# One weight panel issued ahead of the constants, another panel loaded in two transfers, in a one-core transformer kernel

## What was changed

Panel 0 is issued in front of the constants and the small pieces; panels 1 to 3 stay behind them. Panel 3 is loaded by two transfers of one row block (1 MB) each: the first counts on the slot's semaphore, the second on `extra_in`, for which TensorE waits before the matmuls of the second row block. The later wait on `extra_in` is raised by 16 accordingly.

```diff
             def load_ada(j):
                 g, jj = j // 4, j % 4
+                if j == 3:
+                    dst = at("ada", j, 2, 2048)
+                    load("ada", j, dst[:, 0:1, :], w_ada[:, 6:7, 0:2048])
+                    sp.dma_start(dst[:, 1:2, :], w_ada[:, 7:8, 0:2048]).then_inc(s["extra_in"], 16)
+                    return
                 load("ada", j, at("ada", j, 2, 2048), w_ada[:, 2 * jj:2 * jj + 2, 2048 * g:2048 * g + 2048])
...
+            load_ada(0)
             sp.dma_start(const[:, :], A["shape_const"]).then_inc(s["const_loaded"], 16)
             for piece in PIECES[:EARLY]:
                 sp.dma_start(*row_piece(*piece)).then_inc(s["early_loaded"], 16)
-            for j in range(4):
+            for j in range(1, 4):
                 load_ada(j)
...
                 for kk in range(2):
                     k = 2 * jj + kk
+                    if j == 3 and kk:
+                        pe.wait_ge(s["extra_in"], 16)
                     for q in range(4):
...
-                        pe.wait_ge(s["extra_in"], 32)
+                        pe.wait_ge(s["extra_in"], 48)
```

## The program it belongs to

```python
cond = jax.nn.silu(c)                              # 1024 values
mod = (cond @ w_ada[l] + b_ada[l])[:, None, :]     # w_ada: 1024 x 6144, float32
sh1, sc1, gt1, sh2, sc2, gt2 = jnp.split(mod, 6, axis=-1)
h = rmsnorm(x, g_norm_mix[l]) * (1.0 + sc1) + sh1  # x: 256 x 1024
c_q, c_kv, k_pe, dil, gates = jnp.split(h @ w_in[l], split_at, axis=-1)
```

## Where the time went without the edit

| | before |
|---|---|
| time, median of 3 runs | 2386.7 us (2386.51 to 2388.38) |
| profiled execution, its time / its span | 2384.55 us / 2382.9 us |
| busy share PE / DVE / ACT | 87% / 49% / 18% |
| bytes moved | 668.95 MB, mean 281 GB/s |
| granted TensorE clock, mean | 0.933 |

### Its profile

The page is one execution under the profiler, slowest core; times in us unless marked ns, Lnnn a source line. Parts: engine busy times, 40 slices in busy tenths (PEclk is TensorE's granted clock), DMA queues, the critical chain, the costliest instruction groups (busy, mean ns, idle before and its releaser), DMA issues. The chain is left out here.

```text
span 2382.9 us, 30126 instructions
## 1 busy us (share of the span) xinstructions
PE 2075.6 (87%) x12452; PEld 1433.4 (60%) x12452; DVE 1161.0 (49%) x2277; ACT 437.8 (18%) x906; POOL 51.0 (2%) x65
## 2 busy tenths in 40 slices
PE   7999999997666666666666699999999999999998
PEld 5787888862222222222221258878999459899953
DVE  6999897331000001101110028564877656687774
ACT  2232211220000000000000012351333014333311
POOL 0111110000000000000000000000000000000000
PEclk9999999998877878787787799999999999999999
DMA  8758876789999999999999996443554446544530
GB/s 297 262 122 251 230 203 226 263 372 428 427 428 428 428 429 428 428 429 428 429 428 427 428 407 224 161 155 120 175 177 159 178 146 237 205 166 162 177 141 18
DMA packets 161037, 668.95 MB, mean 281 GB/s; under 512 B 11237, under 2 KB 64014, under 8 KB 131998
## 3 DMA queue, kind: packets, MB, share of 16 engines
q1 hardware_dynamic: 148638, 645.15, 68.7%
q0 software_dynamic: 11008, 16.78, 3.6%
q10 hardware_dynamic: 1280, 5.44, 0.6%
HBM read 666.27 MB, written 17.86 MB: 287 GB/s over the span
## 5 line engine op out<-in xcount | busy, mean ns | idle before, releaser
L1776 PE MATMUL PS<-arena,hT 128*32 128x512 f32 x2048 | 307.4, 742 | 160.5 <-DMA arena<-in_w_up_dram 125.8
L1776 PEld LDWEIGHTS PS<-arena,hT 128*32 128x32 f32 x2048 | 65.3, 125 | 381.1 <-DMA arena<-in_w_up_dram 200.3
L1830 PE MATMUL PS<-arena,hT 128*32 128x512 f32 x1008 | 171.0, 815 | 92.3 <-DMA arena<-in_w_down_dram 86.4
L1413 PE MATMUL PS<-hT,arena 128*128 128x256 f32 (+1 forms) x1136 | 247.8, 380 | 0.6 <-ACT hT L845 0.6
L2313 DVE SCALAR_TENSOR_TENSOR arena<-arena 128x512 f32<-128x512 f32 (+2 forms) x514 | 246.3, 546 | 0.8
L2316 DVE TENSOR_TENSOR arena<-arena 128x1024 f32<-128x1024 f32 (+2 forms) x283 | 232.1, 841 | 27.4 <-PE PS L2112 23.1
L2316 DVE TENSOR_TENSOR hT<-hT,PS 128x512 f32<-128x512 f32 x16 | 16.4, 1027 | 463.9 <-PE PS L1776 463.9
L1413 PEld LDWEIGHTS PS<-hT,arena 128*128 128x128 f32 (+1 forms) x1136 | 210.9, 189 | 32.6 <-issue 2.8
L2068 PE MATMUL PS<-hT,arena 128*128 128x128 f32 x1408 | 164.9, 275 | 0.6 <-DVE hT L2316 0.6
L2068 PEld LDWEIGHTS PS<-hT,arena 128*128 128x128 f32 x1408 | 160.9, 192 | 1.0 <-DVE hT L2316 1.0
L1830 PEld LDWEIGHTS PS<-arena,hT 128*32 128x32 f32 x1008 | 32.8, 130 | 213.8 <-DMA arena<-in_w_down_dram 136.4
(11 more groups left out here) (347 smaller groups left out, 2434.4 us busy)
## 6 DMA issues: line engine op xcount, KB each, us to landing
arena<-in_w_gate_dram SPq DMA_DIRECT2D x64, 2048.0 KB, 40.9
arena<-in_w_up_dram SPq DMA_DIRECT2D x64, 2048.0 KB, 40.7
arena<-in_w_down_dram SPq DMA_DIRECT2D x63, 2048.0 KB, 38.3
arena<-in_ffn_w_up_dram SPq DMA_DIRECT2D x32, 2048.0 KB, 8.2
arena<-in_w_in_dram SPq DMA_DIRECT2D x36, 1024.0 KB, 8.7
arena<-in_ffn_w_down_dram SPq DMA_DIRECT2D x16, 2048.0 KB, 7.8
arena<-in_w_ada_dram SPq DMA_DIRECT2D x12, 2048.0 KB, 12.4
arena<-in_ssd_w_in_dram SPq DMA_DIRECT2D x10, 2048.0 KB, 9.9
```

What stands on the lines that cost most here:

```text
L1413: mm = pe.matmul(dsts[i % parts], l, r, start=(i < parts), stop=(i >= parts * (n - 1)), skip_group_check=parts > 1)
L1776: mm = pe.matmul(PS[32 * f:32 * f + 32, 1 + half, :], xe[:, 32 * (2 * pi + k):32 * (2 * pi + k) + 32], w[:, k, 512 * f:512 * f + 512], sta ...
L1830: mm = pe.matmul(PS[32 * q:32 * q + 32, 4 + n, :], htr[:, P * q + 32 * pi:P * q + 32 * pi + 32], w[:, q, 512 * n:512 * n + 512], start=(pi ...
```

## Expected

The prediction took the w_ada transfers to set the end of the first 35 us; up to 2.2 us won there, against a first transpose about 2 us later, left 2386.7 - 0.4 = 2386.3 us, range 2384.2 to 2389.2.

## Timing with the edit

The edit hardly moved the run time (+0.16%).

| | before | changed |
|---|---|---|
| median of 22 runs each, taken together | 2385.73 us (2383.28 to 2388.38) | 2388.5 us (2387.94 to 2390.89) |
| ratio | | 1.0016, 95% interval 1.0010 to 1.0021 |
| profiled execution's span | 2382.9 us | 2386.7 us |

A forecast was written before the change was run, and what follows sets the result against it.

The forecast's parts named there:

- the delay of the first transpose: TensorE's first transpose, at 9.42 us, waits for the last small piece, now behind 2 MB; expected about 2 us later.
- The idle start: First 9 us, where DMA engines move only 232 GB/s; part of the 5 us for 2 MB was to fall there.
- The transfers' side: Transfers of w_ada in the first 35 us: earlier landing of panel 3 and fewer matmuls after it, together up to 2.2 us.
- the filled gap: Panel 0 issued at about 0.8 us uses the slow first 9 us: at most 3.8 us, a third taken, 1.3 us.
- The half panel less of matmuls behind the last landing: Panel 3's second half needs only 0.96 us of TensorE matmuls after it instead of 1.92.
- nearly in time: The projection's own panel was said to arrive nearly in time already before the change; no size given.
- The sum: End of panel 3's matmuls from 32.45 to about 31.9 to 32.2 us, gain some 0.4 us: 2386.7 - 0.4 = 2386.3 us.
- waits would take up part of the delay: TensorE's 2.19 us idle for panel 3 absorbs delay: work before panel 3 moves from 28.34 to about 30.3 us.
- VectorE's later start: VectorE loses its early start but has slack before the modulation is needed; no size given.
- the strongest way to the other side: Strict queue order delays the first transpose by the full 5 us; TensorE reaches panel 3 at 33.3 us; time 2389.5 us.

## Review

### Why the prediction was wrong on the direction

The forecast was 2386.3 us, a gain of 0.4 us on a base of 2386.7 us, in a range of 2384.2 to 2389.2 us and within 0.2% with 0.93. The time, 2388.5 us (ratio 1.0016, interval 1.0010 to 1.0021), lies in the range, but a small gain was forecast and a small loss came.

**The main cause.** The constants and the small pieces, which TensorE needs for its first matmul, were put behind 2 MB of a panel that it needs much later. The constants landed 13.7 us after their issue instead of 5.6, the first transpose moved from 9.42 to 15.79 us, and 3.18 us of it reached the first projection. The time rose by 2.8 us. With panel 0 first and nothing else changed the kernel took 2388.32 us against 2384.94 (ratio 1.0013, interval 1.0004 to 1.0022); with panel 3 split and nothing else changed it took 2384.37 us (0.9995, 0.9986 to 1.0004).

**The step that failed: the delay of the first transpose.** It was put at about 2 us, by counting 5 us for 2 MB at 400 GB/s and letting most of that fall into the idle start. It was 6.37 us. Two errors are in it:

- The idle start was not filled. It was taken in part for a lack of issued work, but the first 9 us moved 232 GB/s before and 230 GB/s after, though 2 MB more had been issued by 1.3 us. So nothing was won there, and all of panel 0's time came on top of the constants; the 1.4 us beyond the 5 us were not taken apart. There was room all the same: with half of panel 0 ahead the first 9 us moved 245 GB/s, and with the constants and small pieces on ScalarE's queue 303 GB/s. Why the changed kernel's order left it unused is not shown.
- The panel also slowed the other queue. x, the 1 MB of input that ScalarE issues, landed a median of 12.1 us after its issue instead of 7.4. Its second half was issued at 1.7 us and took 13.1 us, so it was there at 14.8 us; TensorE needs both halves for the transposes of x, and could not have begun them earlier than that even with the constants in time. How much of the 3.18 us each of the two causes would cost by itself is not shown. The nearest run moved the constants and the pieces to ScalarE's queue ahead of x: they came earlier (first transpose at 11.60 us), but TensorE waited for x until 23.84 us, and the kernel took 2397.66 us.

**The transfers' side.** The landing of panel 3 was to come 1.3 us earlier by the filled gap. By the DMA issues (6.27 us for the second half, 23.7 us to landing) it came at 30.0 us, 0.5 us earlier, and it didn't matter: TensorE was not there before 33.71 us. The half panel less of matmuls behind the last landing (0.96 us) was sized rightly where it applies: with the split alone the last half panel began at 30.57 us and took 1.06 us, and the projection started 0.58 us earlier; the rest went into a wait for the projection's own panel, which had been called "nearly in time". With panel 0 first it gains nothing.

**The sum.** The gain of 0.4 us does not even follow from the forecast's own terms. With TensorE free for panel 3 at 30.3 us and 1.92 us of matmuls to do, panel 3 ends at 32.3 us, 0.2 us earlier than the 32.45 us of before, as long as its second half is there in time.

**What was right.** That waits would take up part of the delay: the forecast counted 2.19 us of them, the wait for panel 3; TensorE had 2.7 us to give up with the wait for panel 2, and 6.05 us of delay became 3.18. With half of panel 0 first the delay was 2.78 us, panel 3 began at 30.38 us against 30.53, and the time was 2385.54 against 2384.94 us (ratio 1.0004, interval 0.9995 to 1.0013), no clear change. VectorE's later start (15.00 instead of 6.65 us) was indeed absorbed: it still waited 4.37 us for the modulation. The shift went on to the end: 3.51 us at 1667 us and 3.8 us in the span. And the strongest way to the other side, strict order in the queue, was the right mechanism. It gave 2.8 us more than before, 2389.5 us (above the top of the stated range), with 5 us of delay and a start of panel 3 at 33.3 us; 33.71 was measured. That it is so close is partly luck: the delay was put 1.37 us too low and the slack 0.55 us too low, and the two work against each other. It should have been the forecast: nothing in the profile showed that a queue lets later transfers pass.

### What to carry to other kernels

Before a large transfer is put in front of small ones in a queue, ask who is waiting for the small ones first: here each MB ahead cost the first matmul about 3 us (9.42, 12.20 and 15.66 us with 0, 1 and 2 MB ahead), and the slack that could take it was the 2.7 us of later waits for panels. A low transfer rate at the very start is no proof of room for any transfer that is put there: here 2 MB issued first left the first 9 us at 230 GB/s, while another division of the work between the queues reached 303. Transfers of smaller packets in another queue were slowed by the large packets too (x landed a median of 12.1 instead of 7.4 us after its issue), so the order has to be judged over both queues.

### What the runs showed of the hardware

- **The start of the transfers.** Bytes moved in the first 3 us and the next 3 us were 0.23 and 0.59 MB before, 0.11 and 0.70 MB with 2 MB more issued by 1.3 us: nearly the same sum, 0.82 and 0.81 MB. But it is no fixed run-up: with half of panel 0 first they were 0.20 and 0.84 MB, and with panel 0 first and the constants on ScalarE's queue 0.27 and 1.19 MB. From 6 to 9 us the four ran at 425, 420, 387 and 421 GB/s. What sets the first 6 us stays open.
- **Sharing between queues.** Where both queues had work, they mostly moved equal numbers of packets, whatever their size: 77 and 80 from 3 to 6 us and 143 and 147 from 9 to 12 us in the changed kernel, 177 and 183 from 6 to 9 us with half of panel 0 first. There are exceptions, which stay unexplained, among them 117 and 84 from 6 to 9 us in the changed kernel, and in the kernel before 103 and 166 from 3 to 6 us and 170 and 286 from 6 to 9 us. The Trainium skill, "DMA: Bandwidth & Descriptors", section "Queues, rings and completion order", says that each DMA engine goes round-robin between the queue rows at the granularity of a packet; if the profile's packets are those that the Trainium skill means, the equal counts agree with that rule and the exceptions don't.
- **Clock.** In the profiled execution of the kernel with the split alone, the granted clock was 0.89 of the full 2.4 GHz from 66 to 82 us (0.50, the lower level of 1.2 GHz, from 72 to 74 us), while the kernel before had 1.00 there; TensorE had idled 2.31 us just before 71.28 us. Its lead (0.58 us at the projection) became a lag of 0.71 us by the longer idle time alone (the profile names nothing that TensorE waited for), since the matmul behind it started at 71.28 against 70.57 us; then the next 4 and 32 matmuls took 2.07 and 7.85 us instead of 1.13 and 7.07, and the lag was 1.73 us at 99.66 against 97.93 us. With half of panel 0 first TensorE idled 1.88 us at the same place and the clock stayed at 1.00. So in this execution a longer idle time and a lower clock together cost more than the split gained; at 1667 us it was still 0.67 us behind. Whether the other ten runs had the same fall is not known. The rows, first of before and then of the kernel with the split alone (stretch, length, busy PE, PEld, DVE, ACT, POOL, clock, DMA share, GB/s):

```profile
66.00:82.00 16.00, 14.55 (x67) 12.17 (x66) 15.79 (x31) 2.54 (x8) 0.78 (x1) 1.00 0.84 315
```

```profile
66.00:82.00 16.00, 13.69 (x56) 11.49 (x55) 15.79 (x31) 1.58 (x5) 0.78 (x1) 0.89 0.72 277
```
